# A decoder layer on 8 cores: a new issue order, decay rows by transposes, sums per half row

### Which function is being tuned?

```python
def reference(x, mem, ...):                     # x (1, 1024, 1024), mem (1, 256, 1024), fp32
    h = rms_norm(x, norm_mix_g)
    proj = h @ w_in
    fox_qkv, fox_f, gdn_qkv, gdn_b, gdn_a, gdn_z = split(proj)
    fq, fk = rms_norm(fq), rms_norm(fk)         # 8 heads of 64
    o_a = rms_norm(forgetting_attention(fq, fk, fv, fox_f + fox_f_bias))
    gq, gk, gv = silu(causal_conv(gdn_qkv))     # 4 heads of 128, gq and gk l2-normed
    g = -exp(A_log) * softplus(gdn_a + dt_bias)
    o_b = rms_norm(gated_delta_rule(gq, gk, gv, g, sigmoid(gdn_b))) * silu(gdn_z)
    x = x + concat(o_a, o_b) @ w_out
    cq = rms_norm(rms_norm(x) @ w_cq)           # 4 heads of 128
    ck, cv = split(rms_norm(mem) @ w_ckv)
    x = x + softmax(cq @ ck.T * scale) @ cv @ w_co
    return x + square(relu(rms_norm(x) @ w_mlp1)) @ w_mlp2      # 4096 wide

# inside gated_delta_rule, per chunk, with gc the running sum of g:
decay = exp(where(lower, gc[:, None] - gc[None, :], -inf))
```

### What does the change do?

- The simulation that makes the order counts the instruction words of the small products (`small_products`, `FETCH`, `FETCH_RATE`) and holds back a large group of them while too few are there. `STREAM` and `RANK` are new, and so is the order of all steps.
- A decay row is put into PSUM by four transposes of a broadcast column in place of a product of ones with a diagonal matrix that VectorE built. The same is done in `q_dec`.
- The high half of the third split tile has its own room `w_hi2`; later tiles alternate between the first two rooms.
- `wout`, `cq` and `wco` are cut into parts, the residual sums are done per half row, and the first MLP parts wait for single k-columns of the split activations.
- The last two quarters of the memory values (`cv`) of the second 128 memory tokens come after `cq`.

```diff
-STREAM = [(tile[:-1], int(tile[-1])) for tile in """gk0 gv0 gq1 fk0 gk1 gv1 fv0 fk1 gq0 fq0 fq1 fq3 fq2 gk2 gv2 fv1 z0
-z1 gq2 fk2 gk3 gv3 fv2 fk3 gq3 fv3 z3 z2""".split()]
+STREAM = [(tile[:-1], int(tile[-1])) for tile in """gk0 gv0 fk0 gq1 gk1 gv1 gq0 fv0 fk1 fq0 fq3 fq2 fq1 gk2 gv2 fv1 z0 z1 gq2 gk3 fk2 gv3 fv2 fk3 gq3 z2
+z3 fv3""".split()]
 SPLIT = [m for m in STREAM if m in GKV or m in FKV]
 OWN_TILES = [m for m in STREAM if m not in SPLIT]
 WSLOTS = 3
+HIGH = [0, 1, 2] + [(n - 1) % 2 for n in range(3, len(SPLIT))]
+BEFORE = {n: SPLIT[max(i for i in range(n) if HIGH[i] == HIGH[n])] for n in range(3, len(SPLIT))}
...
-    return [(("k_t", g, h), .43, [("A", 2.), ("A", .3)]), (("k_g", g, h), 0, [("D", .23), ("D", .69)]),
+    return [(("k_t", g, h), .43, [("A", 2.), ("A", .3)]), (("k_g", g, h), 0, [("D", .23)]),
             (("k_e", g, h), 0, [("A", .2)]), (("k_d", g, h), 0, [("D", .69)]),
             (("v_t", g, h), .44, [("D", .69)]),
-            (("dec", g, h), 1.1, [("A", 1.48)]),
+            (("dec", g, h), .7, [("A", 1.48)]),
...
+LATE = 2
+FETCH, FETCH_RATE = 256, 45.
+
+
+def small_products(step):
+
+    return 32 if step[0] in ("lq", "tq") else 8 if step[0] in ("lt", "tlt") and step[-1] == 5 else 0
...
-    stream("tail", [(("wout", 0), 3.46, []), (("wout", 1), 3.46, [("D", 1.22)]), (("norm", 1), 0, [("A", 1.75)]),
-               (("xT", 1, 0), .44, [("D", .69)]), (("xT", 1, 1), .44, [("D", .69)]),
-               (("cq",), 6.9, [("A", 1.35), ("D", .69), ("A", .5), ("D", .69)]), (("cqT",), .44, [("A", .69)]),
+    stream("tail", [(("wout", 0), 3.46, [("D", .69)]), (("wout", 1), 1.73, []), (("xT", 1, 0), .44, [("D", .69)]),
+               (("wout", 2), 1.73, [("D", .69)]), (("norm", 1), 0, [("A", 1.75)]), (("cq", 0), 1.73, []),
+               (("xT", 1, 1), .44, [("D", .69)]), (("cq", 1), 5.2, [("A", 1.35), ("D", .69), ("A", .5), ("D", .69)]),
+               (("cqT",), .44, [("A", .69)]),
                (("xs",), 1.8, [("D", 1.23), ("A", 2.), ("D", 1.45)]), (("xpT", 0), .44, [("A", .59)]),
                (("xpT", 1), .44, [("D", .69)]), (("co",), 3.5, [("A", .59)]), (("wco", 0), 3.46, [("D", .69)]),
-               (("wco", 1), 3.46, [("D", .69)]), (("norm", 2), 0, [("A", 1.75)]),
-               (("xT", 2, 0), .44, [("A", 1.2), ("D", 1.2)]), (("xT", 2, 1), .44, [("A", 1.2), ("D", 1.2)])], False)
+               (("wco", 1), .87, []), (("xT", 2, 0), .44, [("A", 1.2), ("D", .4)]), (("wco", 2), 2.6, [("D", .69)]),
+               (("norm", 2), 0, [("A", 1.75)]), (("xT", 2, 1), .44, [("A", 1.2), ("D", .4)])], False)
...
-    for n in range(2, len(SPLIT)):
-        after(("split", n), ("proj", *SPLIT[n - 2], 1, KT - 1))
+    for n in BEFORE:
+        after(("split", n), ("proj", *BEFORE[n], 1, KT - 1))
...
-    for a, b in ((("wout", 1), ("norm", 1)), (("norm", 1), ("xT", 1, 0)), (("xT", 1, 1), ("cq",)), (("cq",), ("cqT",)),
+    for a, b in ((("wout", 0), ("wout", 1)), (("wout", 1), ("wout", 2)), (("wout", 0), ("xT", 1, 0)), (("wout", 2), ("norm", 1)),
+                 (("wout", 2), ("xT", 1, 1)), (("xT", 1, 0), ("cq", 0)), (("cq", 0), ("xT", 1, 1)), (("xT", 1, 1), ("cq", 1)),
+                 (("norm", 1), ("cq", 1)), (("cq", 1), ("cqT",)),
                  (("cqT",), ("xs",)), (("xs",), ("xpT", 0)), (("xpT", 1), ("co",)), (("co",), ("wco", 0)),
-                 (("wco", 1), ("norm", 2)), (("wco", 1), ("xT", 2, 0)), (("xT", 2, 1), ("ff", 0)), (("norm", 2), ("relu", 0))):
+                 (("wco", 0), ("wco", 1)), (("wco", 1), ("wco", 2)), (("wco", 0), ("xT", 2, 0)),
+                 (("wco", 2), ("norm", 2)), (("wco", 2), ("xT", 2, 1)), (("ff", 0), ("xT", 2, 1)), (("xT", 2, 0), ("ff", 0)),
+                 (("wco", 2), ("ff", 0)), (("xT", 2, 1), ("ff", 2)), (("norm", 2), ("relu", 0)), (("cq", 1), ("cv", 1, 4 - LATE))):
         after(b, a)
-    after(("cq",), ("load", B_CQ))
+    after(("cq", 0), ("load", B_CQ))
...
+            if small_products(step) > 16:
+                at_best = max(at_best, fetched_at + (4 * small_products(step) - fetched) / FETCH_RATE)
...
+            if small_products(step):
+                fetched = min(FETCH, fetched + (start - fetched_at) * FETCH_RATE) - 4 * small_products(step)
+                fetched_at = start
...
+        w_hi2 = sb("w_hi2", [P, KT, P], F32R, first)
+        first.close()
...
+        def high_room(n):
+
+            return w_hi[:, HIGH[n], :, :] if HIGH[n] < 2 else w_hi2[:, :, :]
...
-            def decay_sum(step, dst, diag, mask):
+            def decay_sum(step, dst, sums, mask):
 
                 wait_free(pe, *step)
-                mm(dst, ones, diag, start=True, stop=True)
                 for c in range(4):
+                    nc.tensor.transpose(dst[:, P * c:P * (c + 1)], sums[:, c:c + 1].to_broadcast([P, P]), ident)
                     op = mm(dst[:, P * c:P * (c + 1)], bf[:, 0, :], bf[:, mask, :], start=False, stop=True,
                             skip_group_check=True)
                 signal(op, *step)
 
             def dec(g, h):
-                pe.wait_ge(sem["g_diag"], nth("dec", g, h))
+                pe.wait_ge(sem["g_gu"], nth("k_g", g, h))
                 if nth("dec", g, h) == 1:
                     pe.wait_ge(sem["prepared"], 1)
-                decay_sum(("dec", g, h), bank("U%d" % h), tmT[:, h, :, :].rearrange("p c n -> p (c n)"), 2)
+                decay_sum(("dec", g, h), bank("U%d" % h), gu[:, g, h, 0, :], 2)
...
+            def wout_part(h, ks, starts=False, ends=None):
+
                 w = block_ready(B_OUT + h)
-                if part == 0 and h == 0:
-                    wait_free(pe, "wout", 1)
-                for k in range(4 * part, 4 * part + 4):
+                if starts:
+                    wait_free(pe, "wout", 2)
+                for k in ks:
                     op = mm(bank("F")[:, halves[h]], mixT[:, k, :], wide(w)(k), start=(k == 0), stop=(k == KT - 1))
-                if part == 1 and h == 1:
-                    signal(op, "wout", 1)
+                if ends == 0:
+                    op.then_inc(sem["wout_first"], 1)
+                elif ends:
+                    signal(op, "wout", 2)
+
+            def woutf(h):
+                pe.wait_ge(*emptied("mixT", 0))
+                wout_part(h, range(4), starts=(h == 0))
+
+            def wout(i):
+                if i == 0:
+                    pe.wait_ge(*emptied("mixT", 1))
+                wout_part(min(i, 1), (range(4, 8), range(4, 6), range(6, 8))[i], ends=(0, None, 1)[i])
...
             def xT(i, h):
-                for hh in range(2):
-                    pe.wait_ge(*emptied(*(("wout", 1) if i == 1 else ("wco", hh))))
+                if i == 1 and h == 0:
+                    pe.wait_ge(sem["x1_first"], 1)
+                else:
+                    pe.wait_ge(*emptied(*(("wout", 2) if i == 1 else ("wco", 2 * h))))
                 turn4(("xT", i, h), bank("U%d" % h), lambda c: x1[:, i - 1, HALF * h + P * c:HALF * h + P * (c + 1)])
 
-            def cq_():
-                for h in range(2):
-                    pe.wait_ge(*emptied("xT", 1, h))
+            def cq_(part):
+                pe.wait_ge(*emptied("xT", 1, part))
                 w = block_ready(B_CQ)
-                rows_times(("cq",), bank("SC"), lambda k: xgT[:, k, :], wide(w), KT)
+                if part == 0:
+                    wait_free(pe, "cq", 1)
+                for k in (range(2), range(2, KT))[part]:
+                    op = mm(bank("SC"), xgT[:, k, :], wide(w)(k), start=(k == 0), stop=(k == KT - 1))
+                if part:
+                    signal(op, "cq", 1)
...
+            def wco(i):
+
+                h = min(i, 1)
+                if i < 2:
+                    pe.wait_ge(*emptied("co"))
+                    wait_free(pe, "wco", 2 * h)
                 w = block_ready(B_CO)
-                rows_times(("wco", h), bank("P%d" % h), lambda k: coT[:, P * k:P * (k + 1)],
-                           lambda k: w[:, D * k + HALF * h:D * k + HALF * (h + 1)], XH)
+                for k in (range(4), range(1), range(1, 4))[i]:
+                    op = mm(bank("P%d" % h), coT[:, P * k:P * (k + 1)], w[:, D * k + HALF * h:D * k + HALF * (h + 1)],
+                            start=(k == 0), stop=(k == XH - 1))
+                if i != 1:
+                    signal(op, "wco", i)
...
-                if n < QUARTERS:
-
-                    pe.wait_ge(sem["xg_lo_done"], 2 + 3 * (n // 2))
-                    if n % 2:
-                        pe.wait_ge(*emptied("xT", 2, n // 2))
                 pe.wait_ge(sem["part_lo"], n + 1)
                 hi, lo = part_hi[:, n % HI_SLOTS, :], part_lo[SLOT[B_FF + n // QUARTERS]][:, c, :]
                 if w == 1:
@@ -1170,6 +1217,10 @@
                     for i in range(2):
                         k, cols = 2 * c + i, slice(HALF * i, HALF * (i + 1))
                         for a, (x, w_) in enumerate(passes((xg_hi, xg_lo), (hi, lo))):
+                            if f == 0 and a == 0:
```

(125 more changed lines are left out.)

2 lines of the change are left out of this document (removed).

### Where does the old version spend its time?

How to read it: one execution, slowest core, us unless ns; L and a number is a source line. 1 busy time by engine, 2 the same in 40 slices (tenths; PEclk the granted TensorE clock), 3 DMA queues, 4 the chain that set the end, 5 groups by cost and what they waited for, 6 DMA issues and landing times.

```text
span 558.9 us, 8124 instructions; the slowest of 8 cores (549.0 to 558.9 us)
## 1 busy us (share of the span) xinstructions
PE 510.0 (91%) x3214; PEld 384.9 (69%) x3214; DVE 357.1 (64%) x604; ACT 244.8 (44%) x413; POOL 4.0 (1%) x11
## 2 busy tenths in 40 slices
PE   1998898899799999999998899879999879999997
PEld 1776686678677877876877677676544447888885
DVE  3864899778465685725669677633422537888883
ACT  5812636740141335413361121332413537888882
POOL 0000000000000000000000000000000000000000
PEclk9998998999699999999999899979999899999999
DMA  8903111013210111301111020397279655999900
GB/s 242 317 9 113 39 38 39 0 39 114 77 39 1 38 39 38 115 0 39 38 39 38 4 76 2 116 317 283 79 230 322 272 190 225 319 332 342 364 34 38
DMA packets 9780, 69.77 MB, mean 125 GB/s; under 512 B 1136, under 2 KB 1392, under 8 KB 6800
## 3 DMA queue, kind: packets, MB, share of 16 engines
q1 hardware_dynamic: 9744, 69.26, 37.0%
HBM read 68.73 MB, written 0.52 MB: 124 GB/s over the span
## 4 chain that ended last, share of the span: by engine, by line
PE 76%; DVE 11%; ACT 5%; issue 4%; DMA 4%; DVEq 0%; SPq 0%; ACTq 0%
PE ps L839 25%; PE ps L1173 8%; PE ps L1183 8%; PE ps L1088 5%; PE ps L804 4%; PE ps L810 3%; PE ps L918 3%; PE ps L860 3%; PE ps L1063 3%; PE ps L1075 3%; PE ps L978 2%; PE ps L825 2%; DMA memT<-memx 1%; PE ps L898 1%; PE ps L985 1%
## 5 line engine op out<-in xcount | busy, mean ns | idle before, releaser
L839 PE MATMUL ps<-x_hi,w_hi 128*128 128x512 f32 x256 | 108.7, 425 | 8.0 <-DVE g_in L1661 3.3
L839 PE MATMUL ps<-x_lo,w_hi 128*128 128x512 f32 x256 | 102.1, 399 | 0.0
L839 PE MATMUL ps<-x_hi,w_lo 128*128 128x512 f32 x256 | 102.0, 398 | 0.0
L2005 DVE TENSOR_TENSOR part_lo<-block,part_hi 128x1024 fp32r<-128x1024 f32 x64 | 75.0, 1222 | 18.9 <-ACT part_hi L1484 18.9
L1484 ACT CAST part_hi<-block 128x1024 fp32r<-128x1024 f32 x64 | 64.7, 1048 | 11.1 <-DMA block<-wblocks 4.6
L839 PEld LDWEIGHTS ps<-x_hi,w_hi 128*128 128x128 f32 x256 | 49.6, 194 | 19.8 <-issue 7.4
L839 PEld LDWEIGHTS ps<-x_hi,w_lo 128*128 128x128 f32 x256 | 49.3, 193 | 11.0
L839 PEld LDWEIGHTS ps<-x_lo,w_hi 128*128 128x128 f32 x256 | 49.6, 194 | 8.2 <-issue 0.2
L1203 ACT ACT_TABLE_LOAD x21 | 26.9, 1283 | 32.3 <-DVE kf L1681 18.6
L1088 PE MATMUL ps<-block,memT 128*128 128x512 f32 x64 | 30.4, 610 | 0.0
L1301 ACT CAST w_hi<-wraw 128x1024 fp32r<-128x1024 f32 x16 | 16.7, 1041 | 27.4 <-DMA wraw<-wstream 16.8
(11 more groups left out here) (294 smaller groups left out, 857.8 us busy)
## 6 DMA issues: line engine op xcount, KB each, us to landing
block<-wblocks SPq DMA_DIRECT2D x22, 2048.0 KB, 13.6
wraw<-wstream SPq DMA_DIRECT2D x28, 512.0 KB, 3.7
x_raw<-xt SPq DMA_DIRECT2D x8, 512.0 KB, 11.8
mem_tok<-memtok SPq DMA_DIRECT2D x2, 512.0 KB, 17.9
memT<-memx SPq DMA_DIRECT2D x1, 1024.0 KB, 8.1
cst<-consts SPq DMA_DIRECT2D x1, 708.0 KB, 14.0
x_own<-x_mine SPq DMA_DIRECT2D x1, 512.0 KB, 10.4
out<-sq_t SPq DMA_DIRECT2D x2, 256.0 KB, 2.1
```

The costliest lines, as they stand in the source:

```text
L839: op = mm(bank(bank_of(last)), w[:, k, :], r[:, k, halves[h]], start=(k == 0 and a == 0), stop=(k == KT - 1 and a == 2))
L2005: tt_(part_lo[SLOT[B_FF + n // QUARTERS]][:, n % QUARTERS, :], raw_part(n), part_hi[:, n % HI_SLOTS, :].bitcast(F32), ALU.subtract).then_i ...
```

### What were the times without the change?

| | us |
|---|---|
| time, median of 3 (558.17 to 560.4) | 559.58 |
| the profiled execution: its own time | 560.69 |
| the profiled execution: span of the slowest core | 558.9 |
| span of the eight cores | 549.0 to 558.9 |
| TensorE busy, slowest core | 510.0 (91%) |
| VectorE busy | 357.1 (64%) |
| ScalarE busy | 244.8 (44%) |
| chain that ended last: TensorE / VectorE / ScalarE / issue / DMA | 76 / 11 / 5 / 4 / 4% |

### Faster or slower?

Run time went down by 1.3%.

The changed kernel took 552.02 us (551.32 to 553.45) where the kernel before took 559.99 us: ratio 0.987, 95% interval 0.984 to 0.991. Measured again later, beside the last experiments, its ratio was 0.990 (0.987 to 0.993). The ratios leave out the executions in which the cores of one die ran at a lower clock (one of the kernel before's four, at 568.2 us). The profiled execution took 553.45 us, and its slowest core spans 551.7 us (the eight cores 541.9 to 551.7).

A forecast was written before the change was run, and what follows sets the result against it. TensorE, busy for 91% of the span, was taken to bound the kernel. From 559.6 us, 4.5 for less work and 6.8 for fewer waits (3.1 + 3.7) came off, 2.5 for shifts was added: 550.8 us, range 542.5 to 560.0.

The forecast's parts named there:

- The nine decay rows by transposes: Decay sums on TensorE: transposes replace fp32 products against ones, removing about 4.5 us and nine VectorE diagonals.
- The wait for xg_lo: TensorE's 2.4 us wait, aimed at by half-row sums and first products needing only xg_hi's first columns; about a third counted.
- the wait for the normalised cq: TensorE's 3.1 us wait, counted whole: the last two quarters of the memory values are held back to fill it.
- The issue wait in front of the small products: TensorE's 6.2 us wait with no producer to blame; the order spaces instruction words, and about a third is counted.
- the waits at the start: TensorE's 2.6 us w_lo wait: the third tile's high half no longer waits for first-tile products; about a third counted.
- 2.5 us for shifts: Charge for the new order, such as a hole after memT's 8.1 us load, where z2 and z3 (5.4 us) stood.
- the early waits: TensorE's waits before the small products (6.2 us) and for w_lo (2.6 us), each counted at about a third.

### Why was the prediction right, and which of its steps were not?

The prediction was 550.8 us (542.5 to 560.0), against 552.0 us measured; its total held partly by luck: a term of 3.1 us was empty, and one that had been counted at 0.8 us brought 3.0 to 3.4 us.

- Main cause. Two pieces of code make nearly all of the gain, about half each; the new order of the first stage adds nothing that could be measured. (1) The nine decay rows by transposes: a sum takes 0.66 us of TensorE instead of 1.10 us. Alone in the kernel before they gave 2.0 us of time (1.1 to 3.0) and 3.3 us of the cores' mean span, with TensorE busy for 503.9 instead of 507.9 us. Undone in the changed kernel, the ratio to the kernel before went from 0.987 or 0.990 (measured twice) to 0.997. (2) The new end of cross attention, with residual sums per half row and first MLP products that wait for single columns: the stretch from the transposes of cq (cqT) to the first MLP product went from 26.7 to 22.4 us (mean of the cores), of which the MLP gave back 0.9 us. With both, the other new code and the old order up to the output projection the ratio was 0.985 (0.978 to 0.992), all of the measured gain. Between that kernel and the one with the decay rows alone, cqT starts at the same time (425.7 and 425.9 us), so the 3.0 us between them behind it are the new end's; no run took its parts one by one.
- The nine decay rows by transposes were put at 4.5 us less work, from the busy times of the groups. By the starts of the instructions they take away 4.0 us of TensorE's work; the time of the slowest core fell by 2.0 us. The mechanism was right and the term too large.
- The wait for xg_lo, the low half of the MLP's input, was counted at a third of 2.4 us. It stood for nearly half of the gain: it went to 0.3 us, and 0.8 us of waiting ahead of the transposes went too. Half of the transposes moved behind the first MLP products, whose first 48 took no longer for it (13.0 us from start to start, mean of the cores, both times).
- The step that failed: the wait for the normalised cq was counted whole, 3.1 us, because two quarters of the memory values are held back. It is 3.1 us after the change too. In the order of the kernel before these quarters already stood behind cqT, and they do so after it: the new rule bars them from standing ahead of cq but does not bring them into the gap, where one group of transposes stands alone. The diff had a rule and a name for it; I took the name for the effect and did not look at where the steps fall. Putting two other quarters of the values right behind cq's products took the wait away, and the time fell by 0.6%, from a ratio of 0.990 to 0.984.
- The issue wait in front of the small products was put at 6.2 us and a third of it counted. It did shrink, from 5.8 to 1.9 us, and bunching the groups again cost 0.7 to 1.0%. So did the waits at the start, which were counted at a third as well: with the third tile's high half in one of two rooms again the wait for g_in was 3.4 instead of 0.5 us, and the ratio was 0.993 (0.990 to 0.997). But the order that holds both pays for them elsewhere: with the old order and these waits in place, the same code was as fast.
- Against this I had charged 2.5 us for shifts, expecting them where the own-token tiles had filled the load of memT. Such waits are there (2.4 us in front of the first memory values, and 1.7 us for a weight block in the slowest core), and with 1.6 and 1.3 us for probs, 1.9 us for f_in and 2.3 us for the first gq tile the new idle time is larger than the charge. So the early waits and the shifts were both too small in the sum, and cancelled: up to cqT TensorE was idle for 37.1 us before and for 36.9 us after (mean of the cores). The clock is not the reason: it fell from 0.95 to 0.86 in 300 to 350 us but rose elsewhere, 0.97 before and 0.98 after up to cqT.

What stays open: why the MLP takes 0.9 us more after an earlier start (0.3 us of it is the wait for xg_lo, the rest is busy time, with half of the transposes in it); why cqT started 4.0 us later in the later profile of the same kernel (428.5 against 424.5 us, with 2.1 us more of idle time); and whether the new order is worth a microsecond or two either way, which the interval of the run with the old order does not tell.

### What carries over to other kernels?

- Where fillers are scheduled by a rule, read in the resulting order which step stands in the gap; a constraint that keeps work from being done early does not put it where it is wanted. Moving two fillers into the gap gave 0.6% here; the whole new order of the first stage gave nothing that could be measured. Compare the sum of the waits up to a fixed point, not the waits that the change aimed at.
- When the last reduction of a stage feeds the next stage's first products by columns, cut it into halves and let the next stage start on the first half.
- Cost a change of short, interleaved TensorE work by the starts of its neighbours, not by the busy sums of its groups: those overlap.

### What did the runs show of the hardware?

- A long run of very small products stalls for want of nothing that the trace shows. In the kernel before, after 167 records of 32x16 products TensorE stood still for 4.03 us; timeline of core 2:

```profile
138.88 0.50 PE L918 MATMUL ps<-lt_t,q_tmp 32*32 32x16 f32 x39
143.41 1.41 PE L918 MATMUL ps<-lt_t,q_tmp 32*32 32x16 f32 x89 [4.03 <-issue]
```

  In the changed kernel, with own-token tiles between the groups, these waits came to 0.2 to 3.7 us in all by core (mean 1.9), and bunching the groups brought back 4.6 us. That fits a supply of instructions that is slower than products about 10 ns apart, but no record shows the supply itself. The Trainium skill ("Runtime: NRT & Kernel Launch", Instruction fetch mechanics) has the fetch hidden behind the rate at which instructions are issued; if these stalls are fetches, it was not hidden here.
- Waits can cost more than their length, where the granted clock falls behind them. Around 310 us of the changed kernel VectorE's steps in the inverse leave TensorE short gaps (2.2 us idle in 310 to 325 us on core 1), and the granted clock stayed at 0.55 of full speed over those 15 us, though TensorE was busy for 12.8 of them. The Trainium skill ("TensorE: Matmul & The Clock Gate", Part 1) describes two levels, 1.2 and 2.4 GHz; the trace agrees, stretches of 5 us there read 0.50 and 1.00. And where one 3.1 us wait was filled, the clock of 400 to 450 us rose from 0.95 to 1.00 (mean of the cores).
- Chips differ by more than some effects here: the same kernel took 560.3 us at a granted clock near 0.975 on one, and 563.3 us near 0.967 on another. Only ratios taken beside the kernel before carry over.
